# Sparse attention by pairs of tiles: query products of a pair in two row groups of TensorE, value products in two column groups

**Profiler page.** How to read it: one execution, slowest core, us unless ns; L and a number is a source line. 1 busy time by engine, 2 the same in 40 slices (tenths; PEclk the granted TensorE clock), 3 DMA queues, 4 the chain that set the end, 5 groups by cost and what they waited for, 6 DMA issues and landing times. The chain is left out here.

```text
span 2647.4 us, 26042 instructions
## 1 busy us (share of the span) xinstructions
PE 2391.5 (90%) x8852; PEld 1175.9 (44%) x8857; DVE 1054.4 (40%) x2131; ACT 528.3 (20%) x1440; POOL 388.3 (15%) x408
## 2 busy tenths in 40 slices
PE   6999699799999999975999998959799999989996
PEld 2433454454444444432444447844454444434442
DVE  2799662443333223225003324950353333222225
ACT  2113241211111111101002215930211111111110
POOL 0441370011111111100000001300001111111110
PEclk8999799889999999987999997979899999999998
DMA  6865201859989899977222202010568989989977
GB/s 245 324 238 191 80 1 46 328 219 401 379 344 404 343 381 415 408 295 265 91 69 79 71 11 80 1 69 27 224 245 348 381 338 399 382 326 417 410 318 307
DMA packets 167233, 655.23 MB, mean 247 GB/s; under 512 B 27146, under 2 KB 28330, under 8 KB 132798
## 3 DMA queue, kind: packets, MB, share of 16 engines
q1 hardware_dynamic: 105376, 460.59, 44.8%
q10 hardware_dynamic: 32640, 125.84, 12.1%
q0 software_dynamic: 29088, 67.16, 6.5%
HBM read 627.24 MB, written 65.06 MB: 261 GB/s over the span
## 5 line engine op out<-in xcount | busy, mean ns | idle before, releaser
L1496 PE MATMUL ps<-w_ffn,work_ffn 128*128 128x512 f32 (+1 forms) x2080 | 711.3, 610 | 19.3 <-issue 16.3
L1496 PEld LDWEIGHTS ps<-w_ffn,work_ffn 128*128 128x128 f32 (+1 forms) x2080 | 275.2, 168 | 386.7 <-issue 386.7
L1522 PE MATMUL ps<-ring,moe_ffn_hidT 128*128 128x512 f32 (+1 forms) x1040 | 362.1, 606 | 4.1 <-DVE moe_ffn_hidT L1817 2.2
L1811 DVE TENSOR_TENSOR moe_ffn_hid<-moe_ffn_hid,ps 128x256 f32<-128x256 f32 x98 | 41.3, 421 | 626.4 <-ACT moe_ffn_hid L1629 626.4
L1342 POOL DMA_INDIRECT parts_scratch<-work_ffn,moe_ffn_index_out x98 | 99.1, 1012 | 946.9 <-DVE work_ffn L1827 946.3
L1629 ACT ACTIVATE moe_ffn_hid<-ps 128x256 f32<-128x256 f32 x98 | 37.6, 384 | 962.0 <-PE ps L1496 962.0
L2041 PE MATMUL ps<-hT,ring 128*128 128x512 f32 x512 | 222.5, 592 | 0.0
L1827 DVE TENSOR_TENSOR work_ffn<-ps,gate_b 128x512 f32<-128x512 f32 x196 | 135.5, 692 | 177.4 <-PE ps L1522 177.4
L1522 PEld LDWEIGHTS ps<-ring,moe_ffn_hidT 128*128 128x128 f32 (+1 forms) x1040 | 132.1, 167 | 164.8 <-issue 161.3
L2112 DVE SCALAR_TENSOR_TENSOR ssd_in_conv<-ps,ssd_in_tapsT,ssd_in_conv 128x511 f32<-128x511 f32 (+2 forms) x96 | 71.9, 749 | 269.5 <-ACT ssd_in_conv L2078 267.2
L578 PE MATMUL ps<-ring,hT 128*128 128x512 f32 (+1 forms) x384 | 166.8, 586 | 2.0 <-PEq L285 2.0
(11 more groups left out here) (371 smaller groups left out, 2292.4 us busy)
## 6 DMA issues: line engine op xcount, KB each, us to landing
w_ffn<-exp_w_dram SPq DMA_DIRECT2D x260, 1024.0 KB, 14.2
ring<-exp_w_dram ACTq DMA_DIRECT2D x120, 1024.0 KB, 17.3
ada_piece<-ada_w_dram SPq DMA_DIRECT2D x40, 1024.0 KB, 5.3
w_ffn<-parts_scratch SPq DMA_DIRECT2D x16, 2048.0 KB, 10.7
ring<-ssm_w_in_dram SPq DMA_DIRECT2D x24, 1024.0 KB, 5.1
ring<-even_w_in_dram SPq DMA_DIRECT2D x10, 1024.0 KB, 8.5
ring<-exp_w_dram SPq DMA_DIRECT2D x10, 1024.0 KB, 11.9
ring<-ada_w_dram SPq DMA_DIRECT2D x8, 1024.0 KB, 12.4
```

Of the source, the lines that this page charges most:

```text
L1496: mm = pe.matmul(bank(g, 2 + n % 2)[k * part:(k + 1) * part, :].rearrange("p (w n) -> p w n", w=2), rowsT[:, n % 2, j, k * part:(k + 1) * ...
L1522: mm = pe.matmul(bank(g, 5 + half)[k * part:(k + 1) * part, :], hidT[:, n % 2, j * P + k * part:j * P + (k + 1) * part], slots[:, (u.w + k ...
```

**Timings so far.**

- time, median of 3 runs: 2645.9 us (2641.56 to 2646.16)
- profiled execution: its own time: 2649.24 us
- profiled execution: span: 2647.4 us
- TensorE (PE) busy: 2391.5 us, 90%
- VectorE (DVE) busy: 1054.4 us, 40%
- ScalarE (ACT) busy: 528.3 us, 20%
- GpSimd (POOL) busy: 388.3 us, 15%
- mean granted TensorE clock: 0.946
- attention stage: from 315.5 us to 409.4 us of the span

**Computes.**

```python
def dsa_attention(q, k, v, qi, ki, wi, pos, rel_bias, q_gain, k_gain):   # T=512, 8 heads of 64, one key head
    q = rmsnorm(q, q_gain)
    k = rmsnorm(k, k_gain)
    ...
    # per block of 128 queries: the 128 best causal keys by an index score, then
    bias = rel_bias[t5_bucket(posb[:, :, None] - pos_sel)]
    logits = (jnp.einsum('bqhd,bqkd->bhqk', qb, k_sel).astype(jnp.float32) * dh ** -0.5
              + jnp.moveaxis(bias, -1, 1).astype(jnp.float32))
    logits = jnp.where(valid[:, None], logits, -jnp.inf)
    p = jax.nn.softmax(logits, axis=-1).astype(v.dtype)
    return jnp.einsum('bhqk,bqkd->bqhd', p, v_sel)
```

**Change tried.** Tiles 2p and 2p + 1 are worked on as a pair. They have the same width, one is an odd and one an even tile of queries. The turn stage now writes the queries of even tiles to partitions 0 to 63 of qaT and those of odd tiles to partitions 64 to 127, and the keys to both halves of kaT. TensorE issues the query products of the two tiles in turn, each on 64 rows of its array of its own, in two parts of the width (one for 128 keys), after the mask's products and into different banks. The value products of the two tiles are issued in turn into two column groups of one bank. The steps, the probabilities and the logits' banks are held four times instead of twice. For the 16 tiles of over 256 keys VectorE makes three of the four steps and GpSimd one, and ScalarE scales the probabilities instead of VectorE; for the 16 others the work stays divided as before. Each engine's loop goes by pairs.

```diff
@@ -738,6 +738,8 @@
         pos_quad = sb("pos_quad", [4, P])
         delta = sb("delta", [P, AH])
         rest = sb("rest", [P, 4, AH])
+        tiles = lambda half, h: m.qaT[DH * half:DH * half + DH, :, h].rearrange("p (a q) -> p a q", q=16)
+        tiles_of = lambda b, half: b.rearrange("p (a two q) -> p a two q", two=2, q=16)[:, :, half, :]
         with nc.Block() as block:
             @block.sync
             def _(sp):
@@ -799,7 +801,10 @@
                 act.wait_ge(s.q_gain, 1)
                 for r in range(AH // 2):
                     act.wait_ge(s.tr, 2 * RH + r + 1)
-                    act.activation(m.qaT[:, :, 2 * r], bank(g, r)[0:DH, :], ACT.Copy, scale=m.q_gain[0:DH, :]).then_inc(s.ev_a, 1)
+                    for half in range(2):
+                        ev = act.activation(tiles(half, 2 * r), tiles_of(bank(g, r)[0:DH, :], half), ACT.Copy,
+                                            scale=m.q_gain[0:DH, :])
+                    ev.then_inc(s.ev_a, 1)
             @block.vector
             def _(dve):
@@ -815,9 +820,14 @@
                 dve.wait_ge(s.q_gain, 1)
                 for r in range(AH // 2):
                     dve.wait_ge(s.tr, 2 * RH + r + 1)
-                    dve.tensor_scalar(m.qaT[:, :, 2 * r + 1], bank(g, r)[DH:P, :], m.q_gain[DH:P, :], None, ALU.mult).then_inc(s.odd, 1)
+                    for half in range(2):
+                        ev = dve.tensor_scalar(tiles(half, 2 * r + 1), tiles_of(bank(g, r)[DH:P, :], half), m.q_gain[DH:P, :],
+                                               None, ALU.mult)
+                    ev.then_inc(s.odd, 1)
                 dve.wait_ge(s.tr, 2 * RH + AH // 2 + 1)
-                dve.tensor_scalar(m.kaT[:, :], bank(g, 4)[0:DH, :], m.k_gain[0:DH, :], None, ALU.mult).then_inc(s.ev_v, 1)
+                for half in range(2):
+                    ev = dve.tensor_scalar(m.kaT[DH * half:DH * half + DH, :], bank(g, 4)[0:DH, :], m.k_gain[0:DH, :], None, ALU.mult)
+                ev.then_inc(s.ev_v, 1)
                 for h in range(RH):
                     dve.wait_ge(s.ev_a, h + 1)
                     xi = const(g, "xi")[:, h * P:(h + 1) * P].unsqueeze(1).broadcast_to([P, NT, P])
@@ -940,18 +950,27 @@
 def phase_attention(g, proj, m, yT, early, w_out):
     nc = g.nc
-    s = sems(g, "att", "steps_v", "steps_p", "logits", "max", "exp", "prob", "turn", "turned", "out", "stored", "chain")
+    s = sems(g, "att", "steps_v", "steps_p", "logits", "max", "exp", "inv", "prob_a", "prob_v", "turn", "turned", "out", "stored")
     NTILE = T // 16
+    NPAIR = NTILE // 2
     tile = lambda i: NTILE - 1 - i
+    width = lambda i: P * (tile(i) // 8 + 1)
+    NWIDE = sum(width(i) > 2 * P for i in range(NTILE))
+    split = lambda i: 3 if i < NWIDE else 2
+    pair = lambda p: (2 * p, 2 * p + 1)
+    group = lambda i: slice(DH * (tile(i) % 2), DH * (tile(i) % 2) + DH)
     with ExitStack() as local:
         sb = lambda n, sh, dt=F32: local.enter_context(nc.sbuf_tensor(f"att_{n}", sh, dt))
...
+        steps = sb("steps", [P, 4, 4, T], BF16)
+        prob = sb("prob", [P, 4, T])
+        probT = sb("probT", [P, 4, T])
+        nmax = sb("nmax", [P, 4])
+        total = sb("total", [P, 4])
+        inv = sb("inv", [P, 4])
         with nc.Block() as block:
             @block.sync
             def _(sp):
@@ -961,109 +980,144 @@
             @block.tensor
             def _(pe):
...
+                def logits(p):
+                    w = width(2 * p)
+                    if p >= 2:
+                        pe.wait_ge(s.exp, 2 * p - 2)
+                    for i in pair(p):
+                        pe.matmul(bank(g, i % 4)[:, 0:w], m.expand[:, (tile(i) % 8) * P:(tile(i) % 8 + 1) * P],
+                                  m.mask[:, tile(i) // 8, 0:w], start=True, stop=False)
+                    parts = 2 if w > P else 1
+                    for part in range(parts):
+                        at = slice(part * w // parts, (part + 1) * w // parts)
+                        for i in pair(p):
+                            a = 16 * (tile(i) // 2)
+                            pe.matmul(bank(g, i % 4)[:, at], m.qaT[group(i), a:a + 16, :].rearrange("p q h -> p (q h)"),
+                                      m.kaT[group(i), at], start=False, stop=False)
+                    pe.wait_ge(s.steps_v, 2 * p + 2)
+                    pe.wait_ge(s.steps_p, 2 * p + 2)
+                    for i in pair(p):
+                        for j in range(4):
+                            for part in range(3):
+                                mm = pe.matmul(bank(g, i % 4)[32 * j:32 * j + 32, 0:w], m.delta3[:, part, :],
+                                               steps[:, i % 4, j, 0:w], start=False, stop=(part == 2))
+                        mm.then_inc(s.logits, 1)
                 def turn(i):
-                    w, b = P * (tile(i) // 8 + 1), bank(g, 2 + i % 2)
-                    pe.wait_ge(s.prob, i + 1)
+                    b = bank(g, 4 + i % 2)
+                    if i < NWIDE:
+                        pe.wait_ge(s.prob_a, i + 1)
+                    else:
+                        pe.wait_ge(s.prob_v, i - NWIDE + 1)
                     if i >= 2:
                         pe.wait_ge(s.turned, i - 1)
-                    for k in range(w // P):
-                        tr = pe.transpose(b[:, k * P:(k + 1) * P], prob[:, i % 2, k * P:(k + 1) * P], const(g, "ident"))
+                    for k in range(width(i) // P):
+                        tr = pe.transpose(b[:, k * P:(k + 1) * P], prob[:, i % 4, k * P:(k + 1) * P], const(g, "ident"))
                     tr.then_inc(s.turn, 1)
...
+                def values(p):
+                    nk = width(2 * p) // P
+                    pe.wait_ge(s.turned, 2 * p + 2)
+                    if p >= 2:
+                        pe.wait_ge(s.stored, 4 * (p - 1))
                     for k in range(nk):
-                        mm = pe.matmul(b[0:DH, 0:P], proj[:, k, VA:QI], probT[:, i % 2, k * P:(k + 1) * P],
-                                       start=(k == 0), stop=(k == nk - 1))
+                        for i in pair(p):
+                            at = DH * (i % 2)
+                            mm = pe.matmul(bank(g, 6 + p % 2)[at:at + DH, 0:P], proj[:, k, VA:QI],
+                                           probT[:, i % 4, k * P:(k + 1) * P], start=(k == 0), stop=(k == nk - 1))
                     mm.then_inc(s.out, 1)
...
+                for p in range(NPAIR + 2):
+                    if p < NPAIR:
+                        logits(p)
+                    if 1 <= p <= NPAIR:
+                        for i in pair(p - 1):
+                            turn(i)
+                    if p >= 2:
+                        values(p - 2)
             @block.scalar
             def _(act):
                 def exp(i):
-                    w = P * (tile(i) // 8 + 1)
+                    w = width(i)
                     act.wait_ge(s.max, i + 1)
-                    if i >= 2:
-                        act.wait_ge(s.turn, i - 1)
-                    act.activation(prob[:, i % 2, 0:w], bank(g, i % 2)[:, 0:w], ACT.Exp, scale=-1.0,
-                                   bias=nmax[:, i % 2:i % 2 + 1], accum_out=total[:, i % 2:i % 2 + 1]).then_inc(s.exp, 1)
+                    if i >= 4:
+                        act.wait_ge(s.turn, i - 3)
+                    act.activation(prob[:, i % 4, 0:w], bank(g, i % 4)[:, 0:w], ACT.Exp, scale=-1.0,
+                                   bias=nmax[:, i % 4:i % 4 + 1], accum_out=total[:, i % 4:i % 4 + 1]).then_inc(s.exp, 1)
+                def scaled(i):
+                    at = prob[:, i % 4, 0:width(i)]
+                    act.wait_ge(s.inv, i + 1)
+                    act.activation(at, at, ACT.Copy, scale=inv[:, i % 4:i % 4 + 1]).then_inc(s.prob_a, 1)
                 def turned(i):
-                    w = P * (tile(i) // 8 + 1)
+                    w = width(i)
                     act.wait_ge(s.turn, i + 1)
-                    if i >= 2:
-                        act.wait_ge(s.out, i - 1)
-                    act.copy(probT[:, i % 2, 0:w], bank(g, 2 + i % 2)[:, 0:w]).then_inc(s.turned, 1)
+                    if i >= 4:
+                        act.wait_ge(s.out, (i - 4) // 2 + 1)
+                    act.copy(probT[:, i % 4, 0:w], bank(g, 4 + i % 2)[:, 0:w]).then_inc(s.turned, 1)
                 def store(i):
-                    act.wait_ge(s.out, i + 1)
-                    o = bank(g, 4 + i % 2)[0:DH, 0:P].rearrange("p (q h two) -> p h two q", h=4, two=2)
+                    act.wait_ge(s.out, i // 2 + 1)
+                    at = DH * (i % 2)
+                    o = bank(g, 6 + (i // 2) % 2)[at:at + DH, 0:P].rearrange("p (q h two) -> p h two q", h=4, two=2)
                     for odd in range(2):
                         act.copy(yT[64 * odd:64 * odd + 64, 4:8, 16 * tile(i):16 * tile(i) + 16], o[:, :, odd, :]).then_inc(s.stored, 1)
...
+                for p in range(NPAIR + 3):
```

(62 more changed lines are left out.)

**Effect.** The edit saved 0.81% of the run time.

The changed kernel takes 2624.77 us (median of 4 runs, 2620.22 to 2626.75), the kernel before 2646.03 us: a ratio of 0.9919, 95% interval 0.99 to 0.9938, 21 us less. The prediction said 2637 us in 2629 to 2646 us: the direction was right, the size (9 us) was less than half of what was measured.

A forecast was written before the change was run, and what follows sets the result against it. In attention, VectorE and TensorE were almost equally limiting; with overlap, VectorE would set the pace. Savings of 14 and 2 us, less 4 for fill and drain and 2 for the turn stage, gave 2636 us, taken as 2637; range 2629 to 2646.

The forecast's parts named there:

- Overlap on TensorE: Attention stage: both new pairings, query and value products, overlap, so TensorE falls from 3.0 to about 2.2 us a 384-key tile.
- VectorE sets the pace of the wide tiles, at 5.2 us a pair of 384 keys: Attention stage: once TensorE's products overlap, VectorE's loop is the limit, a 384-key pair taking 5.2 us against 6.0.
- ScalarE's scaling comes free: Attention stage: scaling by ScalarE falls into the time of the next steps; no cost of its own was counted.
- the strongest way to the other side: Attention stage: grouped f32 products run one after the other, TensorE keeps its old pace, kernel 2649 us; slower given 0.12.
- The prediction's terms: Attention stage: savings per tile of 0.7 us at 512 keys, 0.4 at 384, 0.4 at 256, 0.25 at 128; 14 us together.
- the slow clock at the start: Attention's first stretch, mean granted clock 0.81, limited by TensorE in its first tiles: less product time saves some 2 us more.
- Fill and drain 4 us: Attention stage: the pipeline fills and drains by pairs, which costs about 4 us.
- Turn stage 2 us: Turn stage ahead of attention: evicting each query bank in two halves and the keys twice costs about 2 us on VectorE's path.

**Why the prediction had the direction right and less than half the size.**

**The main cause.** The attention stage fell from 94.7 to 70.6 us. Three parts carry this. With the order by pairs and fourfold buffers alone it took 86.5 us (kernel 2638.2 us). The overlap of the query and value products of a pair on TensorE and the new division of work (one GpSimd step instead of two, scaling by ScalarE for wide tiles) give the other 15.9 us, about equally: with the overlap undone the stage took 80.5 us and the kernel 2629.7 us, with the division undone 79.6 us and 2632.8 us. Neither alone is enough, since VectorE's and GpSimd's work and TensorE's products lay on top of each other in time. The shares are read from one execution each, and at 512 keys the granted clock differed between them (0.67 to 1.00 in the first 21 us of the stage), so they hold to a few us.

**Overlap on TensorE: right.** The prediction said that f32 products in two row groups and two column groups overlap. Busy time of the value products fell from 24.5 to 13.2 us, that of the query products at 384 keys from 7.3 to 3.7 us. The Trainium skill's page "TensorE: Matmul & The Clock Gate", Part 3, says that small products placed in different groups of the array run concurrently; the trace agrees, here for f32.

**VectorE sets the pace of the wide tiles, at 5.2 us a pair of 384 keys: this step failed.** The prediction took a pair at 384 keys as six steps at 0.53 us on VectorE, plus 2.0 us for the rest of its loop: 5.2 us, above TensorE's 4.4. The pair took 4.2 us. All but 0.1 us of the difference is the step: six took 2.28 us, 0.38 us each. With steps as cheap as this VectorE's loop is no longer the longer one. From the third pair of 512 keys to the last of 384 TensorE is busy without a gap, and before four of the next five pairs' smallest logits VectorE waits for it, 0.16 to 0.28 us. Here are 10 us of the changed kernel, with the busy time of TensorE, its weight loads, VectorE, ScalarE and GpSimd, then the clock:

```profile
354.00:364.00 10.00, 10.00 (x142) 6.91 (x141) 8.54 (x23) 9.11 (x31) 8.05 (x10) 1.00 0.01 2
```

So TensorE sets the pace there, with VectorE close behind. VectorE sets it only in the first two pairs of 512 keys (6.0 and 5.5 us).

The row that gave 0.53 us was read while GpSimd worked on its own steps for most of the time:

```profile
L1043 POOL TENSOR_SCALAR att_steps<-pos_row,pos_edge 128x384 bf16<-128x384 f32 x16 | 19.8, 1250 | 5.7 <-PE ps L976 5.7
...
L1043 DVE TENSOR_SCALAR att_steps<-pos_row,pos_edge 128x384 bf16<-128x384 f32 x16 | 8.3, 560 | 0.0
...
L1043 DVE TENSOR_SCALAR att_steps<-pos_row,pos_edge 128x512 bf16<-128x512 f32 x12 | 7.9, 700 | 0.0
```

These are the groups of steps before (GpSimd, then VectorE twice). The change halves GpSimd's work at these widths, and with that VectorE's steps become cheaper. The test goes both ways. With all four steps of a wide tile on VectorE and none on GpSimd, a step took 0.35 us at 384 keys and 0.40 us at 512, against 0.61 us at 512 keys in the changed kernel, and a stage with a third more steps on VectorE was no longer (69.7 us). With pairs, fourfold buffers and overlap kept but two of four steps back on GpSimd, which then never rested, a step on VectorE took 0.64 us at 384 keys. The Trainium skill's page "SBUF — State Buffer", "Who interferes with whom", says that VectorE's `tensor_scalar` in its two-port mode and GpSimd contend for a shared pair of ports. That VectorE is slowed, the trace shows. That the loser is blocked for the other's whole instruction, as the page says, it does not show: the longest VectorE step at 512 keys was 0.96 us before and 0.91 us after, while GpSimd's took 1.71 and 1.89 us in the mean.

**ScalarE's scaling comes free: right.** In the changed kernel it runs from 353.31 to 354.42 us, beside VectorE's next steps, and the transposes that need it start at 356.14 us, behind TensorE's other work. In the first pairs of 512 keys TensorE's weight loads did wait for it, 3.7 us in all, while VectorE set the pace. With the scaling alone put back on VectorE the stage took 76.2 us. That is 5.6 us more, partly because VectorE's steps then slid beside GpSimd's again (3.10 us for six instead of 2.28). The kernel's median did not show it (2625.0 us), its runs lying up to 12 us apart.

**Not seen: the order by pairs is itself a gain.** The prediction counted pairs only as a cost (fill and drain). Without any overlap a pair at 384 keys took 5.3 us, against 6.0 for two single tiles: each kind of product was done in 0.1 to 0.2 us less than twice the single one, as if each change of kind had a price that pairs pay half as often. With nothing but pairs and fourfold buffers the stage was 8.1 us shorter than before; which of the two gives how much was not tested. For the same reason the strongest way to the other side was priced wrongly. It said that without overlap TensorE keeps its old pace and the kernel takes 2649 us; that kernel was run and took 2629.7 us.

**By width.** The prediction's terms were 5.6 us for the tiles of 512 keys and 2 us more for the slow clock at the start, 3.2 us at 384, 3.2 at 256 and 2 at 128, less 4 for fill and drain. Measured between first smallest logits, so without fill and drain: 31.8 to 20.7 us at 512 keys (11.1 less), 24.2 to 16.4 at 384 (7.8 less), 18.2 to 13.6 at 256 (4.6 less), and at 128 keys 1.61 to 1.07 us a tile (11.3 us over seven tiles before, 6.4 us over three pairs now; about 4 less for eight). Predicted and measured gains differ by about 12 us, and the two wide groups, where the steps' price entered most, hold 8 of them. What the slow clock gave back was not separated: the granted clock was 0.68 in the stage's first 21 us before and 0.75 now. At 256 keys GpSimd's steps ran without a pause, as the prediction had it.

**Fill and drain 4 us: right.** From the stage's start to the first smallest logit it took 7.6 us instead of 5.6; from the last one of the stage (of the last pair now) to its end 5.9 us instead of 3.6.

**Turn stage 2 us: right, but not the last cost ahead of attention.** Retention begins at 289.4 instead of 287.6 us, 1.8 us later. Retention also ran 1.6 us longer in the profiled execution (29.6 against 27.9 us), with the same work at a lower granted clock: 0.76 in its first 12.5 us, against 0.88 before:

```profile
287.50:300.00 12.50, 12.43 (x96) 12.24 (x97) 8.48 (x21) 1.76 (x3) 0.00 (x0) 0.88 0.01 1
```

Ahead of it TensorE stood idle for 11.2 us, against 8.8 us before. In the five other kernels gaps of 9.6, 9.8, 11.0, 11.25 and 11.25 us went with a retention of 28.7, 28.7, 29.6, 29.3 and 29.0 us. That the longer gap is what held the clock down is argued from these rows, not tested.

**What to carry to other kernels.**

Price an instruction in the state that the change creates, not in the one where the row was read: here a VectorE instruction from SBUF to SBUF beside a working GpSimd cost up to twice what it costs alone, so that work taken from GpSimd also sped up VectorE. Then ask again which engine is last: with the cheaper steps it was TensorE. When two engines' loops have the same period, undo each part of a change by itself before the gain is put down to one, and expect a part of it to need both. Doing two tiles at a time halves TensorE's changes between kinds of product, and here it was worth having, with the deeper buffers, even where nothing overlapped.

**What the runs showed of the hardware.**

- A VectorE comparison with a per-partition scalar, 128x512 f32 to bf16 in SBUF, takes 468 to 485 ns while GpSimd stands still and up to 914 ns beside GpSimd's own (955 ns in the kernel before); in a row of them 0.40 us against 0.61 us each. GpSimd's takes 1.7 to 1.9 us in the mean. At 384 keys a VectorE step in a row cost 0.35 us with GpSimd idle, 0.36 us with it at work part of the time, and 0.64 us beside a GpSimd that never rested.
- At 384 keys, six such instructions took 2.28 us in one kernel and 3.10 us in another with as many GpSimd steps in all; in the second, GpSimd's fell almost wholly beside them.
- f32 products of 64 rows in two row groups, and of 64 columns in two column groups, overlap nearly fully: 3.7 us against 7.3 us, and 13.2 us against 24.5 us.
- Two single tiles of 384 keys cost TensorE 6.0 us, the same two as a pair without overlap 5.3 us.
